# Gates and branch products of a token-mixer block computed feature by token, with the weights as the stationary operand

**Profile.** How to read it: one execution, slowest core, us unless ns; L and a number is a source line. 1 busy time by engine, 2 the same in 40 slices (tenths; PEclk the granted TensorE clock), 3 DMA queues, 4 the chain that set the end, 5 groups by cost and what they waited for, 6 DMA issues and landing times.

```text
span 1612.3 us, 18573 instructions
## 1 busy us (share of the span) xinstructions
PE 1277.6 (79%) x7050; PEld 815.9 (51%) x7050; DVE 541.0 (34%) x1026; ACT 417.2 (26%) x799; POOL 37.3 (2%) x62
## 2 busy tenths in 40 slices
PE   9999999999999999999647647648657648558446
PEld 7888888877887888855114114114114115114111
DVE  5655568766767666430200200200200201101003
ACT  5544445656566555411000000000000000000001
POOL 2000001010000000000000000000000000000001
PEclk9999999999999999999878878879869878879877
DMA  9645545444434656799999999999999999999996
GB/s 337 252 174 202 208 166 199 157 156 156 147 136 150 246 187 226 301 414 430 431 432 429 430 432 432 430 432 432 430 432 432 430 431 430 431 431 432 430 429 264
DMA packets 77628, 529.14 MB, mean 328 GB/s; under 512 B 4656, under 2 KB 5376, under 8 KB 53904
## 3 DMA queue, kind: packets, MB, share of 16 engines
q1 hardware_dynamic: 76816, 524.88, 79.6%
q0 software_dynamic: 768, 3.65, 0.6%
HBM read 526.42 MB, written 2.10 MB: 328 GB/s over the span
## 4 chain that ended last, share of the span: by engine, by line
PE 58%; DMA 37%; DVE 2%; SPq 1%; issue 1%; ACT 1%; DVEq 0%; ACTq 0%
DMA arena<-in_w_up 21%; PE ps L574 13%; DMA arena<-in_w_down 12%; PE ps L576 12%; PE ps L575 12%; PE ps L933 9%; PE ps L973 5%; DMA arena<-in_w_gate 3%; SPq L479 1%; PE ps L868 1%; PE ps L880 1%; PE ps L564 0%; PE ps L842 0%; DVE split L1049 0%; PE ps L784 0%
## 5 line engine op out<-in xcount | busy, mean ns | idle before, releaser
L933 PE MATMUL ps<-arena,late 128*32 128x512 f32 x1776 | 274.1, 700 | 155.8 <-DMA arena<-in_w_up 155.3
L1049 DVE TENSOR_TENSOR split<-arena,split 128x512 fp32r<-128x512 f32 x448 | 307.1, 694 | 228.8 <-ACT split L1560 226.6
L574 PE MATMUL ps<-split 128*128 128x512 f32 x896 | 358.3, 400 | 2.9 <-ACT arena L1653 1.9
L576 PE MATMUL ps<-split 128*128 128x512 f32 x896 | 350.4, 391 | 0.0
L575 PE MATMUL ps<-split 128*128 128x512 f32 x896 | 349.9, 390 | 0.0
L1560 ACT CAST split<-arena 128x512 fp32r<-128x512 f32 x448 | 274.4, 622 | 270.8 <-PE ps L576 265.5
L933 PE MATMUL ps<-late 128*32 128x512 f32 x264 | 131.0, 669 | 92.3 <-DMA arena<-in_w_gate 92.3
L933 PEld LDWEIGHTS ps<-arena,late 128*32 128x32 f32 x1776 | 70.0, 126 | 263.3 <-issue 173.4
L574 PEld LDWEIGHTS ps<-split 128*128 128x128 f32 x896 | 168.8, 188 | 37.3 <-ACT arena L1653 2.4
L576 PEld LDWEIGHTS ps<-split 128*128 128x128 f32 x896 | 168.7, 188 | 36.6
L575 PEld LDWEIGHTS ps<-split 128*128 128x128 f32 x896 | 168.9, 188 | 32.1
(11 more groups left out here) (261 smaller groups left out, 628.1 us busy)
## 6 DMA issues: line engine op xcount, KB each, us to landing
arena<-in_w_up SPq DMA_DIRECT2D x61, 2048.0 KB, 19.8
arena<-in_w_down SPq DMA_DIRECT2D x52, 2048.0 KB, 23.3
arena<-in_w_gate SPq DMA_DIRECT2D x48, 2048.0 KB, 21.3
arena<-in_w_in SPq DMA_DIRECT2D x39, 2048.0 KB, 7.5
late<-in_w_gate SPq DMA_DIRECT2D x15, 2048.0 KB, 14.2
arena<-in_w_out SPq DMA_DIRECT2D x8, 2048.0 KB, 7.7
late<-in_w_down SPq DMA_DIRECT2D x8, 2048.0 KB, 15.1
arena<-in_w_branch_sb SPq DMA_DIRECT2D x4, 2048.0 KB, 7.8
```

The source lines that it names most:

```text
L574: pe.matmul(o, xH[:, kc, cols], wH[b], start=start, stop=False)
L576: mm = pe.matmul(o, xH[:, kc, cols], wL[b], start=False, stop=stop)
L933: mm = pe.matmul(ps[SLOTS * e:SLOTS * e + SLOTS, up, :], xgT[:, kc, SLOTS * e:SLOTS * e + SLOTS], expert_words(it, i, e, c), start=(kc == ...
L1049: dve.tensor_tensor(wL[b], piece_of_ring(c), wH[b].bitcast(F32), ALU.subtract).then_inc(s_wl, 1)
```

**Starting point.**

| what | value |
| --- | --- |
| median of 3 runs | 1613.77 us (1612.65 to 1613.92) |
| the profiled execution, its own time | 1614.09 us |
| its span | 1612.3 us |
| PE busy | 1277.6 us (79%) |
| DVE / ACT busy | 541.0 us (34%) / 417.2 us (26%) |
| L574, L575, L576 (the three products of a piece) | 896 each, 389 ns median |
| PE waits for the copy of the last gate tile (L1653) | 1.9 us, once |
| chain that ended last | PE 58%, DMA 37%, DVE 2% |

**Computes.**

```python
h    = rmsnorm(x, mix_norm_g)                 # (256, 2048)
proj = h @ w_in                               # q,k,v of both branches, g_sb, g_da (2048 each)
# o_sb, o_da: (256, 1024), 8 heads x 128 each
merged = (sigmoid(g_sb) * (o_sb @ w_branch_sb)
          + sigmoid(g_da) * (o_da @ w_branch_diff))   # (256, 2048)
x = x + merged @ w_out
x = x + hierarchical_moe(rmsnorm(x, ffn_norm_g), ...)  # 32 experts, all weights are read
```

**Patch.** Gates and branch products are computed feature by token: `piece_t` makes each 128 x 128 block of `wH` or `wL` stationary and moves the 256 tokens, so a piece is 12 matmuls of 256 columns where it was 6 of 512. This holds for 128 gate pieces and 64 branch pieces. Merged then lies as the output product wants it, and its eight groups of four turns are gone. The token's root now varies along the free axis, so it is spread over all partitions once (`diag`, one matmul with ones, `rsB`). The gate tile is taken by VectorE in one multiplication by `rsB`, ahead of `norm_o`, where ScalarE took it in two scaled copies; two copies of the head (`attnT`, `oT`) go from VectorE to ScalarE. Queries and keys are turned in each head as before.

```diff
+        def piece_t(i, c, kc, banks, start, stop, between=None):
+            pe.wait_ge(s_wl, i * PT + (c + 1))
+            b = c % AHEAD
+            for nb in range(4):
+                o = ps[:, banks[nb // 2], nb % 2 * T:nb % 2 * T + T]
+                cols = slice(nb * P, (nb + 1) * P)
+                pe.matmul(o, wH[b][:, cols], xH[:, kc, :], start=start and nb % 2 == 0, stop=False,
+                          skip_group_check=True)
+                pe.matmul(o, wH[b][:, cols], xL[:, kc, :], start=False, stop=False, skip_group_check=True)
+                mm = pe.matmul(o, wL[b][:, cols], xH[:, kc, :], start=False, stop=stop, skip_group_check=True)
+            mm.then_inc(s_pu, 1)
...
             def gate_piece(p, par=par, i=i):
-                piece(i + TILES_A, 16 * par + p, p % 16, (2 * (par % 2), 2 * (par % 2) + 1),
+                piece_t(i + TILES_A, 16 * par + p, p % 16, (2 * (par % 2), 2 * (par % 2) + 1),
...
-        piece(TILES_A, 0, 0, (0, 1), True, False)
-        piece(TILES_A, 1, 1, (0, 1), False, False)
+        pe.wait_ge(s_dg, 1)
+        pe.matmul(ps[:, 3, 0:T], ones, diag.rearrange("p m d -> p (m d)"), start=True, stop=True).then_inc(s_rb, 1)
+        piece_t(TILES_A, 0, 0, (0, 1), True, False)
+        piece_t(TILES_A, 1, 1, (0, 1), False, False)
...
-                bank = 4 * (c // 16) + c % 2
-                piece(10 + t, c, c // 2, (bank, bank + 2), c % 16 < 2, c % 16 >= 14)
-
-                if t == 1 and c == 20:
-                    pe.wait_ge(s_At, 2)
-                if t == 1 and 20 <= c < 28 and c % 2 == 0:
-                    turn_rows(merged, (c - 20) // 2, (c - 20) // 2)
+                bank = 4 * (c // 16) + 2 * (c % 2)
+                piece_t(10 + t, c, c // 2, (bank, bank + 1), c % 16 < 2, c % 16 >= 14)
...
-                if t == 0 and c in (8, 10, 12, 14):
-                    j = 4 + (c - 8) // 2
-                    if j == 4:
-                        pe.wait_ge(s_Bt, 2)
-                    turn_rows(merged, j, j)
...
+        def take_gate(i, par):                       # VectorE
+            h = 2 * i + par
+            dve.wait_ge(s_pu, h * KC + (G_B + KC + AHEAD))
+            dve.tensor_tensor(gates[:, :, bass.ds(h, 1), :, :].rearrange("p r h m d -> p (r h) (m d)"),
+                              ps[:, 2 * par:2 * par + 2, :].rearrange("p b (j t) -> p (b j) t", j=2),
+                              rsB.unsqueeze(1).to_broadcast([P, 4, T]), ALU.mult).then_inc(s_ge, 1)
...
             for par in range(2):
                 head(i, par)
+                take_gate(i, par)
                 norm_o(2 * i + par)
...
         for j in range(2):
             x_rest(8 + j, oT[:, 2 * j:2 * j + 2, :].rearrange("p c t -> p (c t)"), j)
             if j == 0:
                 rest(H // 2 - 1 + TILES_A, PT + AHEAD - 1)
+                take_gate(H // 2 - 1, 1)
...
-        def take_gate(i, par):                       # ScalarE
-            h = 2 * i + par
-            act.wait_ge(s_pu, h * KC + (G_B + KC + AHEAD))
-            for m in range(TB):
-                ins = act.activation(gates[:, :, bass.ds(h, 1), m, :].rearrange("p r h d -> p (r h) d"),
-                                     ps[:, 2 * par + m, :].rearrange("p (r d) -> p r d", r=4), ACT.Copy,
-                                     scale=rs[:, m:m + 1])
-            ins.then_inc(s_ge, 1)
```

More of the change, by code:

```diff
@@ L204, in temp @@
         return at(used[0] - n, n)
+    rsB = cst[:, C_COS:C_COS + T]
+    diag = at(B_X + 4864, T).rearrange("p (m d) -> p m d", m=TB)
     squares = at(B_X, SLOT).rearrange("p (m d) -> p m d", m=TB)
@@ L225, in build @@
     used[0] = B_X
-    merged = temp(SLOT).rearrange("p (m n) -> p m n", m=TB)
-    part = temp(1024)
+    merged = temp(SLOT).rearrange("p (f t) -> p f t", f=KC)
+    part = temp(1024).rearrange("p (b t) -> p b t", b=4)
     used[0] = B_X
@@ L293, in build @@
     s_ge, s_sig, s_gd = sem("gate_tile_copied"), sem("gates_squashed"), sem("gates_read")
+    s_dg, s_rb, s_rbc = sem("roots_on_diagonal"), sem("roots_spread"), sem("roots_spread_copied")
     s_lam = sem("lambda_sums")
@@ L761, in _ @@
                 if t == 1 and c == 16:
-                    pe.wait_ge(s_Bt, 1)
-                bank = 4 * (c // 16) + c % 2
-                piece(10 + t, c, c // 2, (bank, bank + 2), c % 16 < 2, c % 16 >= 14)
-                if t == 1 and c == 20:
-                    pe.wait_ge(s_At, 2)
-                if t == 1 and 20 <= c < 28 and c % 2 == 0:
-                    turn_rows(merged, (c - 20) // 2, (c - 20) // 2)
+                    pe.wait_ge(s_Bt, 2)
+                bank = 4 * (c // 16) + 2 * (c % 2)
+                piece_t(10 + t, c, c // 2, (bank, bank + 1), c % 16 < 2, c % 16 >= 14)
         def turn_x2(j, bank):
@@ L791, in _ @@
                     pe.wait_ge(s_xl, 16 + max(c // 4 + 1, 4))
-                if t == 0 and c in (8, 10, 12, 14):
-                    j = 4 + (c - 8) // 2
-                    if j == 4:
-                        pe.wait_ge(s_Bt, 2)
-                    turn_rows(merged, j, j)
+                if t == 0 and c == 0:
+                    pe.wait_ge(s_At, 2)
+                if t == 1 and c == 0:
+                    pe.wait_ge(s_Bt, 4)
                 if t == 1 and c == 6:
@@ L1134, in _ @@
         dve.wait_ge(s_fd, 2 + TILES_A - 1)
+        for m in range(TB):
+            ins = dve.tensor_scalar(diag[:, m, :], ident, rs[:, m:m + 1], None, ALU.mult)
+        ins.then_inc(s_dg, 1)
         rope = rope_steps(R_QDA) + rope_steps(R_KDA)
@@ L1145, in _ @@
         take_tile(TILES_A - 1)
+        dve.wait_ge(s_rb, 1)
+        dve.wait_ge(s_roped, 2)
+        dve.tensor_copy(rsB, ps[:, 3, 0:T]).then_inc(s_rbc, 1)
+        dve.wait_ge(s_rbc, 1)
         def head(i, par, last=0):
@@ L1183, in head @@
                     dve.tensor_tensor(zS, zS, ps[:, 4, 0:384], ALU.subtract).then_inc(s_zc, 1)
[L1184 to L1190, removed]
                 if p == 18:
@@ L1225, in _, with gated, take_a @@
         head(H // 2 - 1, 0)
+        take_gate(H // 2 - 1, 0)
         norm_o(H - 2)
         head(H // 2 - 1, 1, last=1)
[L1230 to L1238, removed]
+        def gated(out, br, t, q):
+            src = ps[:, 4 * br + 2 * q:4 * br + 2 * q + 2, :].rearrange("p b (j t) -> p (b j) t", j=2)
+            g = gates[:, :, 4 * br + 2 * t + q, :, :].rearrange("p r m d -> p r (m d)")
+            return dve.tensor_tensor(out, src, g, ALU.mult)
+        def take_a(t, q):
             dve.wait_ge(s_pu, G_C + t * PT + 16 + AHEAD)
             dve.wait_ge(s_sig, 2 * t + 1)
-            src = ps[:, 2 * m:2 * m + 2, :].rearrange("p b (r d) -> p b r d", r=4)
-            ins = dve.tensor_tensor(branch(merged[:, m, t * 1024:(t + 1) * 1024]), src, gate(t, 0, m), ALU.mult)
-            if m == 0:
+            ins = gated(merged[:, 8 * t + 4 * q:8 * t + 4 * q + 4, :], 0, t, q)
+            if q == 0:
                 link(ins)
@@ L1246, in take_a, with take_b @@
                 ins.then_inc(s_At, 1)
-        def take_b(t, m, step):
+        def take_b(t, q, step):
             if step == 0:
@@ L1251, in take_b, with merged_pair @@
                 dve.wait_ge(s_sig, 2 * t + 2)
-                src = ps[:, 4 + 2 * m:6 + 2 * m, :].rearrange("p b (r d) -> p b r d", r=4)
-                link(dve.tensor_tensor(branch(part), src, gate(t, 1, m), ALU.mult))
-            else:
[L1255 to L1260, removed]
+                if (t, q) != (0, 0):
+                    dve.wait_ge(s_Bt, 2 * t + q)
+                link(gated(part, 1, t, q))
+            else:
+                mg = merged[:, 8 * t + 4 * q:8 * t + 4 * q + 4, :]
+                dve.wait_ge(s_At, t + 1)
+                dve.tensor_tensor(mg, mg, part, ALU.add).then_inc(s_Bt, 1)
+        def merged_pair(j):
+            return merged[:, 2 * j:2 * j + 2, :].rearrange("p f t -> p (f t)")
         for j in range(2):
@@ L1278, in _ @@
                     j = (c - 25) // 2
-                    x_rest(16 + j, ps[:, j, :], j)
+                    x_rest(16 + j, merged_pair(j), j)
         def add_out(t, n, m):
@@ L1291, in _ @@
                 if t == 0 and c == 8:
-                    dve.wait_ge(s_Bt, 2)
+                    dve.wait_ge(s_Bt, 4)
                     dve.memset(cell[:, 40:41], 0.0).then_inc(s_gd, 1)
@@ L1643, in head @@
                     act.activation(aT, zS, ACT.Exp).then_inc(s_a, 1)
+                if p == 14:
+                    act.wait_ge(s_att, h + 1)
+                    act.copy(attnT, ps[:, 7, 0:384]).then_inc(s_atT, 1)
+                if p == 16:
+                    act.wait_ge(s_osb, h + 2)
+                    act.copy(oT[:, bass.ds(h, 1), :].rearrange("p h t -> p (h t)"), ps[:, 4, 0:256]).then_inc(
+                        s_ost, 1)
                 if p == 17:
@@ L1669, in _ @@
                 rsqrt_act(act, link, 2 * i + par + 2)
-                take_gate(i, par)
                 take_o(2 * i + par)
@@ L1675, in _ @@
         rsqrt_act(act, link, H)
-        take_gate(H // 2 - 1, 0)
```

(5 more changed lines are left out.)

**After the run.** The kernel now needs 1.1% more time.

| | before | after |
| --- | --- | --- |
| median | 1613.8 us | 1630.7 us (1629.49 to 1631.78) |
| ratio | | 1.0106, 95% interval 1.0093 to 1.0119 |
| span of the profiled execution | 1612.3 us | 1629.5 us |

The kernel became 16.9 us slower, 1.06%. The prediction said 1624 us, 1614 to 1642.

What follows compares the result with a forecast made beforehand. TensorE was taken to set the time up to about 690 us; 3 - 3.5 + 8.5 + 1.4 + 0.5 = about +10 us gave 1624 us, 0.6% slower, range 1614 to 1642.

Steps and rivals of the forecast that it cites:

- What TensorE loses moves the end one for one: Up to about 690 us TensorE sets the time, so its losses or gains there move the end equally.
- their stream starting when the dense part lets go of its buffers: Experts' part: their stream begins when the dense stages release its buffers; no separate size given.
- The load hides, twelve cost about what six did, +3 us: Gate and branch pieces: weight loads hide behind 256-column matmuls, twelve cost what six of 512 did; +3 us taken.
- the upper case with 17 us: Gate and branch pieces: a fixed 14 ns per matmul adds 0.087 us a piece, 17 us over 192 pieces.
- VectorE's multiplication ahead of the norm, seven heads x 1.22 us = +8.5 us: End of each head: VectorE's gate multiplication delays the norm TensorE awaits, 1.22 us in seven heads, +8.5 us.
- The rival in which the norm is late for another reason and TensorE waits no longer: Heads: norm late through, say, ScalarE's work, so only the turns are gone; 1610 us; chance of faster 0.06.
- The copies that VectorE gave up returned nothing: Earlier in each head, where VectorE has idle time: the copies it gives up return nothing.
- The last gate tile is taken later, +1.4 us: After the last head: VectorE reaches the gate tile late, TensorE waits about 3.3 us instead of 1.9, +1.4 us.
- Turns -3.5 us, spreading the roots +0.5 us: Eight groups of turns go, 0.35 plus about 0.09 us each, -3.5 us; the matmul spreading the roots costs about +0.5 us.
- Clock dips behind the new waits: TensorE: clock dips after new waits, as one follows the 1.9 us wait; counted in the upper bound, no separate size.

Runs made afterwards that it cites:

- bf16 series: Changed kernel plus, ahead of the gates, 16 matmuls each of 128, 256, 384 and 512 rounded-type columns, then 16 of 256 in bf16; one execution 1643.1 us.

**Why the prediction was right in sign and range, and where it missed.**

**The main cause of the 16.9 us.** Two costs of nearly equal size, less one gain, all on TensorE's path ahead of the experts. (1) A gate or branch piece is 12 matmuls of 256 columns instead of 6 of 512, and each costs 13 ns beside its columns: 0.120 us against half of 0.227. The kernel before with each of these matmuls cut in two and nothing else changed took 1624.4 us, +10.5. (2) VectorE's new gate multiplication, 1.21 us, stands ahead of the norm that TensorE waits for at the end of every head, and late behind the last one. The changed kernel with that multiplication moved behind the norm took 1620.0 us, 10.7 less; 1.5 of these are a stretch at half clock that its trace doesn't have and that both the kernel before and the changed one have. (3) The eight groups of turns that went give back 2.8 us by the medians (3.7 us in their stage): with them put back the changed kernel took 1633.5 us.

**The budget by stages.** From 1613.8 us: +0.4 us ahead of the heads; heads +5.2 us (matmuls) and +7.6 us (VectorE's order); gap behind them +1.2 us; branches and first output pieces +4.7 us (matmuls) and -3.7 us (turns). That is 15.4 us at the start of the experts' router. The remaining 1.5 us to the 16.9 arise in the experts' part, where the DMA engines are full. No run isolates them: the four executions of the changed kernel lie 2.3 us apart, and in the three kernels of the experiments what was lost by that point and what the median shows differ by at most 0.4 us.

**"What TensorE loses moves the end one for one": right.** 10.1, 6.0 and 19.6 us lost up to the router became 10.5, 6.1 and 19.7 us in the medians with cut matmuls, with the multiplication moved and with the turns put back. Full DMA engines in the second half hide nothing of it. That fits their stream starting when the dense part lets go of its buffers, as the prediction said; no run changed that alone.

**"The load hides, twelve cost about what six did, +3 us": the term that was mis-sized.** The load hides at 256 columns, that is right. But the 14 ns by which 512 columns exceed 512/2.4 = 213 ns were split the wrong way: they were put down mainly to the columns, on a single start-to-start of 0.11 us. In a steady stream they belong to the matmul. Rounding isn't what misled: unrounded, the trace has that pair 0.114 us apart in the kernel before, where the matmul ahead of it has 512 columns, and 0.120 in the changed one, where it has 256, in each of the eight heads. So one pair behind a wide matmul isn't what a stream of narrow ones costs. The prediction named the fixed cost as the upper case with 17 us; measured are 10.5, since the kernel before paid 0.230 and not 0.227 us in much of the heads' stage and had 1.6 us of small waits there that longer pieces swallow. This term was 7.5 us too small, more than the 7 us by which 1630.7 us lies above the forecast of 1624; the other terms were together about 1.4 us too large. The range held because its upper bound was built on the fixed cost. The Trainium skill, "TensorE: Matmul & The Clock Gate", section "Back-to-back issue gap", gives an isolated gap of N/2.4 + 2.5 ns at full clock, by estimate 109 ns for 256 columns. The bf16 series agrees with 109 ns; the rounded float32 type doesn't, with 120 ns, and there the measurement decides.

**"VectorE's multiplication ahead of the norm, seven heads x 1.22 us = +8.5 us": the right mechanism, a size too large.** The heads' stage got 7.6 us shorter once the multiplication stood behind the norm. Against the kernel before, TensorE's idle time at that place grew from 0.27 to 1.08 us in six heads, not by the full 1.22, because longer gate pieces let it arrive later, and from nothing to 0.6 us in the seventh, where TensorE had not stood ready ahead of the norm. That is 5.5 us more idle time; the rest of the 7.6 is mainly the 1.6 us of old waits, which longer pieces alone had removed. The rival in which the norm is late for another reason and TensorE waits no longer falls with it. The copies that VectorE gave up returned nothing, as forecast: the heads' stage takes 225.63 us with cut matmuls alone and as long with all of the change but the multiplication's place.

**"The last gate tile is taken later, +1.4 us": right, and 0.2 us less.** The gap from the last gate matmul to the first branch matmul went from 2.31 to 3.51 us.

**"Turns -3.5 us, spreading the roots +0.5 us": right.** 3.7 us in their stage. From the first dense matmul to the first turn of the heads it takes 0.5 us more than before (9.19 to 277.77 against 9.30 to 277.35), and 0.1 us more with cut matmuls alone (9.59 to 277.72), so the spreading costs about 0.4 us.

**"Clock dips behind the new waits": no new one.** The changed kernel has the one half-clock stretch that the kernel before had too, after the gap behind the heads. The 1.1 us waits between heads were followed by none: the granted clock of the heads' stage stays at 1.00.

**What to carry to other kernels.**

Price a matmul as columns plus a fixed part, and get the fixed part from two widths of the same data type in the trace, over a steady stream and not one pair behind a wider matmul: swapping the operands turns 6 x 512 into 12 x 256 columns, and here that cost 10.5 us to save 3.7 us of turns. When work moves to an idle engine, look at what stands next in that engine's order and who waits for it: 1.21 us in each head, on an engine that is 33% busy, cost 7.6 us in the heads' stage, more than the added matmuls did there (5.2 us), and moving it behind the awaited result got it back.

**What the runs showed of the hardware.**

- In a steady stream of the rounded float32 type each matmul costs 13 ns beside its columns at 2.4 GHz, at 256, 384 and 512 columns alike, with a fresh weight block each time; in bf16, with the same block loaded again and again, 2.5 ns. The loads are recorded with 188 ns in the first and 98 ns in the second. Whether the type or the load makes the difference stays open.
- At the lower of the two clock levels this part vanishes. After the gap of 2.31 us the granted clock of the kernel before was 0.5 from 501.1 to 504.5 us, and its matmuls of 512 columns started 0.427 us apart (six in 2.56 us, 501.64 to 504.20 below), 512/1.2 ns; those of 256 columns after started 0.213 us apart (twelve in 2.56 us, 515.13 to 517.69 in the timeline of the changed kernel above), 256/1.2. The Trainium skill, "TensorE: Matmul & The Clock Gate", section "Back-to-back issue gap", gives N/1.2 for this level, and both traces agree. Timeline of PE before, and a window of it (columns as in the tables of stages):

```profile
501.64 0.63 PE L576 MATMUL ps<-split 128*128 128x512 f32 x1
...
503.34 0.63 PE L574 MATMUL ps<-split 128*128 128x512 f32 x1
503.77 0.63 PE L575 MATMUL ps<-split 128*128 128x512 f32 x1
504.20 0.54 PE L576 MATMUL ps<-split 128*128 128x512 f32 x1
```

```profile
501.20:504.40 3.20, 3.20 (x9) 2.51 (x8) 2.99 (x11) 2.64 (x5) 0.00 (x0) 0.50 0.00 0
```

- At 128 columns matmuls and weight loads both started 0.112 us apart, so the loads set the pace. The Trainium skill, "TensorE: Matmul & The Clock Gate", section "LDWEIGHTS (loading the stationary operand)", gives P/1.2, by estimate 107 ns for 128 columns; the spacing is 5 ns above it, and a load's recorded duration is 188 ns. Matmuls of 256 columns, at 0.120 us, lie only just above what hides a load.
- The gap behind the heads was followed by half clock where it lasted 2.21, 2.31 or 3.51 us, and by none in the one trace where it lasted 2.80 us. Its length alone doesn't decide; what does was not isolated, and that stretch is worth 1.5 us.
- Matmuls of 512 columns ran at 0.230 us in much of the heads' stage and at 0.227 in the stages of dense products; those of 256 columns kept 0.120 in both. In the series of widths the first nine of 512 columns lay 0.224 to 0.236 us apart and the rest 0.227. The cause stays open.
